# Group 1 of two ConvFFNs: the gate pair in other PSUM banks, and the token sums in another order

### Which function is being tuned?

```
def conv_ffn(h, prev, w_up, conv_w, w_down):
    up = h @ w_up                                   # (1024+32, 1024) @ (1024, 2*2816)
    gate, val = up[..., :D_FF], up[..., D_FF:]
    gate_c, new_prev = causal_conv(gate, prev, conv_w)   # depthwise, width 3
    return (jax.nn.silu(gate_c) * val) @ w_down, new_prev
...
    h = rms_norm(x, p['norm_ffn'][layer])
    f, cf = conv_ffn(h, ...)
    x = x + f
```

### What was edited?

In group 1 alone, the gate pair writes the banks that the value pair uses (b1=6, b3=7, b2=0, x0=1, x1=2, b4=3 instead of b1=0, b2=1, x0=2, x1=3, b3=4, b4=5). The wait on `gate1` moves from P1 to P6, the one on `hid1` from P5 to P4, and the first down product waits for `gx1` instead of `gC11`. In group 0, VectorE makes the first token sum, then runs `scale` and `hid` of tile 0, then the other sums, in the order TR1, T4, TR2 instead of TR1, TR2, T4. ScalarE rounds TR1 and TR2 after the split of the next weight block and `hid0`'s rounding. POOL makes the low part of TR2 after the early weight operands instead of before them.

```
-                def token_sums():
+                def token_first():
                     dv.wait_ge(*past(ft_hi[l], 4))
...
+                def token_others():
                     g = GAIN[q]
...
-                    for k in range(4):
-                        dv.scalar_tensor_tensor(out=TR[:, 2, k, :], ...)
                     dv.wait_ge(*past(ft_raw[l], 8))
                     for k in range(4):
                         dv.scalar_tensor_tensor(out=early_t4(k), ...)
+                    for k in range(4):
+                        dv.scalar_tensor_tensor(out=TR[:, 2, k, :], ...)
...
                 first_taps(0)
-                token_sums()
+                token_first()
                 scale(v0, 0, 0, ac0.at("smp0"))
                 hid(0, t0 + 2)
+                token_others()
                 gate(1, t0 + 3)
...
                                 if first:
-                                    if name == "P1":
+                                    if name == "P6":
                                         pe.wait_ge(*v0.at("gate1"))
-                                    if name == "P5":
+                                    if name == "P4":
                                         pe.wait_ge(*v0.at("hid1"))
...
-                    pair("g")
+                    pair("g", BANKS["v" if first else "g"])
...
-                            pe.wait_ge(*v.at(("gC11", "gC21")[o], i))
+                            pe.wait_ge(*v.at(("gx1" if first else "gC11", "gC21")[o], i))
...
-                def token_low(j, h):
+                def token_low(j, h, read):
                     pool.wait_ge(*past(ft_hi[l], h))
+                    pool.wait_ge(*past(ft_raw[l], read))
                     pool.tensor_tensor(TL[:, j], TR[:, j], TH[:, j].bitcast(F32), ALU.subtract).then_inc(ft_lo[l][0], 1)
...
-                pool.wait_ge(*past(ft_raw[l], 16))
-                for j in range(3):
-                    token_low(j, 5 + j)
+                token_low(0, 5, 8)
+                token_low(1, 6, 12)
                 early_operands("g", 0, 16)
+                token_low(2, 7, 16)
...
                 gated(ac0, 0, 0, v0.at("c0"))
-                for j in range(3):
-                    token_high(j, 4 * j + 4)
+                token_high(0, 4)
                 step(n + 1, 1, t0 + 2)
                 high(ac0, 0, v0.at("hid0"))
+                token_high(1, 8)
+                token_high(2, 16)
                 half_high("g", "A11", 0, past(raw[0], 16), (tile_done, t0 + 3))
...
-                act.wait_ge(*past(ft_raw[l], 16))
+                act.wait_ge(*past(ft_raw[l], 12))
```

More of the change, by code:

```diff
@@ L958, in hid @@
                     dv.tensor_tensor(tiled(TAPF[:, e, 0:TW]), pset(1), tiled(TAPF[:, e, 0:TW]), ALU.mult).then_inc(v0.sem, 1)
-                def token_sums():
+                def token_first():
                     dv.wait_ge(*past(ft_hi[l], 4))
+                    for k in range(4):
+                        dv.scalar_tensor_tensor(out=TR[:, 0, k, :], in0=chunk(X[:, k, :], 0), scalar=col(GAIN[q], k), in1=TR[:, 2, k, :],
+                                                op0=ALU.mult, op1=ALU.subtract).then_inc(ft_raw[l][0], 1)
+                def token_others():
                     g = GAIN[q]
-                    for k in range(4):
-                        dv.scalar_tensor_tensor(out=TR[:, 0, k, :], in0=chunk(X[:, k, :], 0), scalar=col(g, k), in1=TR[:, 2, k, :],
-                                                op0=ALU.mult, op1=ALU.subtract).then_inc(ft_raw[l][0], 1)
                     dv.wait_ge(*past(ft_raw[l], 4))
@@ L970, in token_sums @@
                                                 op0=ALU.mult, op1=ALU.add).then_inc(ft_raw[l][0], 1)
-                    for k in range(4):
-                        dv.scalar_tensor_tensor(out=TR[:, 2, k, :], in0=chunk(X[:, k + 4, :], 1), scalar=col(g, k + 4), in1=TR[:, 2, k, :],
-                                                op0=ALU.mult, op1=ALU.subtract).then_inc(ft_raw[l][0], 1)
                     dv.wait_ge(*past(ft_raw[l], 8))
@@ L977, in token_sums @@
                                                 op0=ALU.mult, op1=ALU.subtract).then_inc(ft_raw[l][0], 1)
+                    for k in range(4):
+                        dv.scalar_tensor_tensor(out=TR[:, 2, k, :], in0=chunk(X[:, k + 4, :], 1), scalar=col(g, k + 4), in1=TR[:, 2, k, :],
+                                                op0=ALU.mult, op1=ALU.subtract).then_inc(ft_raw[l][0], 1)
                 dv.wait_ge(fz[l], 1)
@@ L993, in group @@
                     i = g - 1
-                    bank = {x: {y: PS[:, BANKS[x][y], 0:CW] for y in BANKS[x]} for x in "gv"}
                     def op(name, out, in0, in1, how, *needs):
@@ L999, in op, with gate_chunk @@
                         dv.tensor_tensor(out, in0, in1, how).then_inc(v.sem, 1)
-                    def gate_chunk(e, b, x):
+                    def gate_chunk(e, b):
                         dv.wait_ge(*te.at(f"gX{e}", i))
@@ L1004, in gate_chunk @@
                         dv.tensor_tensor(GF[:, e, S0 + 4:TW + 4], PS[:, b, CW - DEC:CW], RSTD[:, S0:TW], ALU.mult).then_inc(v.sem, 1)
-                    b = bank["g"]
+                    first = isinstance(g, int) and g == 1
+                    gate_banks = BANKS["v" if first else "g"]
+                    b = {y: PS[:, gate_banks[y], 0:CW] for y in gate_banks}
                     op("gU2", gcol(0, 1), gcol(0, 0), b["b2"], ALU.add, te.at("gP6", i), ac.at("gs1", i))
-                    gate_chunk(0, BANKS["g"]["x0"], 0)
+                    gate_chunk(0, gate_banks["x0"])
                     op("gU3", gcol(1, 0), gcol(0, 0), b["b2"], ALU.add, te.at("gP7", i))
@@ L1012, in group @@
                     op("gC11", gcol(0, 0), b["b1"], chunk(RSTD, 0), ALU.mult, te.at("gP2", i))
-                    gate_chunk(1, BANKS["g"]["x1"], 1)
+                    gate_chunk(1, gate_banks["x1"])
                     op("gC12", gcol(0, 1), gcol(0, 1), b["b3"], ALU.subtract, te.at("gP3", i))
@@ L1020, in down_add @@
                         dv.wait_ge(*te.at(f"d{m}", i))
-                        if not (isinstance(g, int) and g == 1):
+                        if not first:
                             dv.wait_ge(add[q], g * 8 + (m - 15))
@@ L1031, in group @@
                     scale(v, 1, i, ac.at("smp1", i))
-                    b = bank["v"]
+                    b = {y: PS[:, BANKS["v"][y], 0:CW] for y in BANKS["v"]}
                     op("vU2", gcol(0, 1), gcol(0, 0), b["b2"], ALU.add, te.at("vP6", i), ac.at("vs1", i))
@@ L1599, in product @@
                 def product(x, name, op, bank, start, stop):
-                    out, slot = PS[:, BANKS[x][bank], 0:CW], SLOTS[x][op]
+                    out, slot = PS[:, bank, 0:CW], SLOTS[x][op]
                     for k, (rh, rl) in enumerate(token_operand(name)):
@@ L1610, in third_chunk @@
                 def third_chunk(x, ops, bank, i):
-                    out = PS[:, BANKS[x][bank], 0:CW]
+                    out = PS[:, bank, 0:CW]
                     for h, op in enumerate(ops):
@@ L1624, in group, with pair @@
                     first = isinstance(g, int) and g == 1
-                    def pair(x):
+                    def pair(x, banks):
                         for name, op, bank, start, stop in (("P1", "A11", "b1", True, True), ("P5", "S1", "b3", True, True), ("P6", "S2", "b2", True, True),
@@ L1653, in pair @@
                                 pe.wait_ge(*lo.at(x + op, i))
-                                product(x, name, op, bank, start, stop)
+                                product(x, name, op, banks[bank], start, stop)
                             else:
-                                third_chunk(x, ("A11", "A12") if name == "X0" else ("A21", "A22"), bank, i)
-                    pair("g")
+                                third_chunk(x, ("A11", "A12") if name == "X0" else ("A21", "A22"), banks[bank], i)
+                    pair("g", BANKS["v" if first else "g"])
                     pe.wait_ge(*(v0.at("lo1") if first else v.at("lo1", i - 1)))
@@ L1673, in group @@
                         mm.then_inc(te.sem, 1)
-                    pair("v")
+                    pair("v", BANKS["v"])
                 group(1)
@@ L2474, in group, with first_product @@
                     i = g - 1
-                    def first_product(x, needs):
+                    def first_product(x, bank, needs):
                         act.wait_ge(*te.at(x + "P1", i))
@@ L2479, in first_product @@
                             act.wait_ge(*need)
-                        act.activation(gcol(0, 0), PS[:, BANKS[x]["b1"], 0:CW], ACT.Copy).then_inc(ac.sem, 1)
+                        act.activation(gcol(0, 0), PS[:, bank, 0:CW], ACT.Copy).then_inc(ac.sem, 1)
                     def late_operands(x):
@@ L2486, in late_operands @@
                         half_high(x, "S4", i, te.at(x + "P7", i), lo.at(x + "sumS4", i))
```

(5 more changed lines are left out.)

### What does the profiler show before the change?

One profiled execution on the slowest core, in us unless ns is written; L12 is line 12 of the kernel. 1 busy time (PEld: TensorE's weight loads), 2 busy tenths in 40 slices (PEclk: granted clock), 3 DMA queues, 4 the chain that ended last, 5 costly groups with the idle time before them and its releaser, 6 DMA issues.

```text
span 2879.5 us, 45819 instructions
## 1 busy us (share of the span) xinstructions
PE 2795.7 (97%) x17569; PEld 2730.2 (95%) x17569; DVE 1729.9 (60%) x2297; ACT 927.9 (32%) x1663; POOL 1289.7 (45%) x802
## 2 busy tenths in 40 slices
PE   9999999999999999999999999999999999999997
PEld 9987799998999999999999999999999999999996
DVE  8867446555856556666564334555576566556665
ACT  6217644323522222222241111432352222222224
POOL 1106315211666666665552222522146666666654
PEclk9989999999999999999999999999999999999998
DMA  9274331110011111111111111111001111111111
GB/s 326 104 153 161 134 98 59 66 45 29 30 59 45 44 57 58 45 44 44 44 39 51 45 44 51 59 45 66 29 30 44 46 57 44 44 65 51 44 44 61
DMA packets 71161, 187.48 MB, mean 65 GB/s; under 512 B 7296, under 2 KB 28160, under 8 KB 69776
## 3 DMA queue, kind: packets, MB, share of 16 engines
q1 hardware_dynamic: 50944, 156.84, 15.5%
q10 hardware_dynamic: 20112, 29.19, 3.5%
HBM read 167.44 MB, written 21.59 MB: 66 GB/s over the span
## 4 chain that ended last, share of the span: by engine, by line
PE 87%; DVE 7%; ACT 3%; issue 1%; DMA 1%; SPq 0%; POOL 0%; ACTq 0%; DVEq 0%; POOLq 0%
PE PS L1142 21%; PE PS L1144 20%; PE PS L1143 20%; PE PS L1605 6%; PE PS L1607 6%; PE PS L1606 6%; PE PS L1291 2%; PE PS L1348 1%; PE PS L1491 1%; PE PS L1311 1%; PE PS L1339 0%; DVE XL L525 0%; DVE HL L834 0%; DVE XQL L822 0%; DVE XQL L828 0%
## 5 line engine op out<-in xcount | busy, mean ns | idle before, releaser
L1142 PE MATMUL PS<-XH,WH 128*128 128x352 f32 x2176 | 707.9, 325 | 8.7 <-DVE TAPF L958 3.1
L1144 PE MATMUL PS<-XH,WL 128*128 128x352 f32 x2176 | 700.5, 322 | 0.0
L1143 PE MATMUL PS<-XL,WH 128*128 128x352 f32 x2176 | 699.1, 321 | 0.0
L1912 POOL TENSOR_TENSOR WL<-WR,WH 128x1024 fp32r<-128x1024 f32 x91 | 226.3, 2487 | 865.5 <-ACT WH L2091 865.5
L1142 PE MATMUL PS<-HH,WH 128*128 128x352 f32 x1662 | 540.5, 325 | 14.8 <-DVE HL L942 9.6
L1144 PE MATMUL PS<-HH,WL 128*128 128x352 f32 x1662 | 534.2, 321 | 0.0
L1143 PE MATMUL PS<-HL,WH 128*128 128x352 f32 x1662 | 534.1, 321 | 0.0
L1142 PEld LDWEIGHTS PS<-XH,WH 128*128 128x128 f32 x2176 | 409.0, 188 | 14.2 <-issue 7.3
L1143 PEld LDWEIGHTS PS<-XL,WH 128*128 128x128 f32 x2176 | 409.9, 188 | 1.0
L1144 PEld LDWEIGHTS PS<-XH,WL 128*128 128x128 f32 x2176 | 410.1, 188 | 0.0
L1142 PEld LDWEIGHTS PS<-HH,WH 128*128 128x128 f32 x1662 | 313.1, 188 | 20.0 <-issue 11.8
(11 more groups left out here) (416 smaller groups left out, 5278.2 us busy)
## 6 DMA issues: line engine op xcount, KB each, us to landing
WR<-in_w SPq DMA_DIRECT2D x144, 512.0 KB, 3.6
LNV<-in_w SPq DMA_DIRECT2D x40, 512.0 KB, 3.4
RA<-in_w SPq DMA_DIRECT2D x40, 512.0 KB, 3.8
WK<-in_w SPq DMA_DIRECT2D x16, 512.0 KB, 5.0
XR<-in_x ACTq DMA_DIRECT2D x8, 528.0 KB, 6.9
X<-in_x SPq DMA_DIRECT2D x8, 528.0 KB, 7.6
out_y<-X SPq DMA_DIRECT2D x6, 704.0 KB, 3.3
WX<-in_w SPq DMA_DIRECT2D x8, 512.0 KB, 6.8
```

Of the source, the lines that this page charges most:

```text
L1142: pe.matmul(out, h, rh, start=start, stop=False)
L1143: pe.matmul(out, h, rl, start=False, stop=False)
L1144: return pe.matmul(out, l, rh, start=False, stop=stop)
L1912: pool.tensor_tensor(WL[:, s, :], WR[:, s, :], WH[:, s, :].bitcast(F32), ALU.subtract).then_inc(w_lo, 1)
```

### What were the times without the change?

| what | value |
| --- | --- |
| time, median of 3 runs | 2881.77 us (2878.69 to 2883.55) |
| profiled execution, its own time | 2881.1 us |
| its span | 2879.5 us |
| TensorE matmul (PE) busy | 2795.7 us, 97% |
| VectorE (DVE) busy | 1729.9 us, 60% |
| ScalarE (ACT) busy | 927.9 us, 32% |
| POOL (GpSimd) busy | 1289.7 us, 45% |
| share of PE in the chain that ended last | 87% (DVE 7%, ACT 3%) |
| mean granted TensorE clock | 0.987 of full speed |

### What was predicted before the run?

TensorE, 97% busy, was taken to bound the kernel; `hid1` 3 to 4 us earlier per layer, against 1.5 us for slow resumption, netted about 2 us in each of two layers, 4 in all: 2877.5 us, range 2868 to 2885.

### What happened to the run time?

Change in run time: +0.32%.

The changed kernel took 2889.13 us (median of 11 runs, 2884.21 to 2895.04), the kernel before 2880.17 us in the same runs (2876.93 to 2883.55). The ratio is 1.0032, 95% interval 1.0023 to 1.0040: slower by 9 us, 0.3%.

A forecast was written before the change was run, and what follows sets the result against it.

The forecast's parts named there:

- The 5.0 us stall that the new banks take away: At group 1's start of each ConvFFN, TensorE's 5.0 us wait on `hid1` ahead of P5 goes, but mostly moves.
- the stall moves to P7: In group 1, TensorE would stall some 5 us ahead of P7 instead, since P7 needs S3's low half.
- S2's sum being ready sooner: On POOL, S2's sum comes sooner; one ground for the estimate of `hid1` 3 to 4 us earlier per layer.
- the clock: TensorE resumes slowly after a stall; that loss, hidden before by S3's lateness, falls behind P7: an estimated 1.5 us per layer.
- `hid1` would come 3 to 4 us earlier: VectorE's chain for tile 1 is less held up by POOL, so `hid1` comes 3 to 4 us earlier per layer.
- the way to the other side: Token subtractions beside VectorE's token sums delay `gate1` and so `hid1` by 3 us a layer: 2888 us; chance of slower 0.10.
- The 1.6 us stall ahead of the fourth tile of group 0, on `hid0`: TensorE's 1.6 us wait on `hid0` goes, since `hid0` now runs ahead of three quarters of the token sums.

### Why was the prediction wrong?

The prediction was 2877.5 us, a gain of 4 us; the kernel took 2889.13 us, a loss of 9 us.

**The main cause.** The 5.0 us stall that the new banks take away was not what set the end of the stage. The product P7 needs the low half of the weight sum S3, which POOL makes only after `hid1` (VectorE's read of group 0's last value bank), its rounding on ScalarE and XL, the low half of the fourth token operand; so the wait moved from P5 to P7. TensorE now resumes there at a granted clock of 0.50 and 0.64 in the two layers, where the loss can no longer hide behind the wait for S3. With 20 unused matmuls in that stall the clock stayed at 1.00 and the loss fell from 0.32% to 0.12%; with S3's low half made ahead of XL the stall went and the kernel was within the noise of the one before (0.07%). With the banks changed alone the kernel took 2885.13 us against 2882.14, 0.12% slower: P7 began no later than before, after a stall of 4.6 us, and ran at a granted clock of 0.57 at first. The new order of the token sums adds to this by making S3's low half 2 us later; with the order changed alone the kernel was 0.09% slower (0.00 to 0.17%). In the traces the two parts lose 3.6 and 3.5 us up to the first down addition, summed over both layers, and the whole change 7.5 us.

**Right: the stall moves to P7.** It was foreseen that TensorE would wait for S3's low half ahead of P7. It stalls there 4.24 and 3.30 us, and in addition 5.0 us ahead of P6 for the low half of the weight sum S2. That one was not foreseen: the prediction counted on S2's sum being ready sooner, and it was, by 3.6 us, but ScalarE rounds it only behind tile 1's gate activation, which waited 6.69 us for VectorE's taps. It costs nothing as long as P7 is later still. With S3's low half made ahead of XL the stall ahead of P7 was gone and the kernel took 2882.77 us against 2882.14 us; the stall ahead of P6 then set when P7 began, so the change still won nothing.

**Right in kind, too small: the clock.** The loss behind P7 was put at 1.5 us per layer. P7 and P2 took 2.5 and 1.8 us longer than before; in layer 0 P7 ran at a granted clock of 0.50. With 20 unused matmuls run in the stall the clock stayed at 1.00 and the first down addition came 2.4 and 1.5 us sooner, although P7 began as late; the loss fell from 0.32% to 0.12%, each against the runs of the kernel before taken beside it.

**Wrong, and the step that turned the sign: `hid1` would come 3 to 4 us earlier.** The prediction's sum is a cost of 1.5 us a layer for the clock, 3 us in all, against 3 to 4 us a layer, some 7 us, that the new order gives. The first term came out near enough: with the banks changed alone the kernel was 3.0 us slower (1 to 6 us by the interval, so the closeness is in part luck). The second did not: with the order changed alone it was 1.2 us slower, where the sum had the order give 7. The sum counted one side of the overlap only, less of POOL's work beside tile 1's taps, and left the other side to a rival. The first side came: the scaling that starts the taps (L915) fell from 3.62 to 1.68 us. But POOL's subtractions, two of the three token subtractions among them, now ran beside VectorE's own token sums, whose twelve instructions behind `hid0` took 15.4 us (4.19 + 4.55 + 0.57 + 6.07) instead of some 6.3. `gate1` (the read of tile 1's gate bank) came 6.9 us later, and of that the taps gave back all but 0.64 us, by which `hid1` was late. Behind it the third token subtraction on POOL, moved there by the change, ran until 807.72 us, so that XL began 1.0 us later, and XL itself took 3.50 us instead of 2.46 beside VectorE's low half of tile 1 (2.97 instead of 1.26 us). S3's low half was 2.0 us later in layer 0 and 2.2 us in layer 1, where 3 to 4 us earlier had been counted on. No run divided these 2 us among `hid1`, the third subtraction and XL; that division is read from the trace alone.

**Half right: the way to the other side.** The prediction named the token subtractions beside the token sums, with `gate1` and `hid1` 3 us late a layer and 2888 us in all. The overlap and the size of the total came, the total in part by luck, for the path was another: `hid1` was 0.64 us late, and about half of the loss is the clock behind P7. With S3's low half ahead of XL, `gate1` and `hid1` were as late as in the changed kernel and nearly the whole loss was gone.

The 1.6 us stall ahead of the fourth tile of group 0, on `hid0`, did go, as foreseen: VectorE's `hid0` started 8.3 us sooner. It brought nothing, for the same reason: TensorE only arrived earlier at its waits for the low halves of S2 and S3, neither of which came sooner.

### What carries over to other kernels?

Before a stall is taken away, look for the next operand that the engine will need and when that is ready; if it comes as late as before, the stall moves on and nothing is won. The place of a stall has a price too: here the slow matmuls behind a 5 us stall cost nothing as long as a later wait hid them, and 2.5 and 1.8 us behind the last long wait, the one ahead of P7. Once that wait was taken away, the next stall ahead of it set the pace. When work of POOL and VectorE is moved in time, count what it newly runs beside, not only what it no longer disturbs.

### What did the runs show of the hardware that was not expected?

- In these traces VectorE's instructions with all their operands in SBUF slow down beside POOL, those with one operand in PSUM do not. Four token sums, with two long SBUF operands, took 2.07 to 2.08 us with POOL idle and 4.19 to 6.07 us beside its subtractions, and POOL's XL took 3.50 instead of 2.46 us beside VectorE's L942. The first read of a gate bank, PSUM and one SBUF operand, took 1.25 us at 780.23 us in the kernel before, in the midst of POOL's subtractions, and 1.26 us where POOL was idle. The Trainium skill ("GPSIMD Engine Reference", Specifications) says that POOL shares its SBUF interfaces with VectorE and that the contention is with instructions of two SBUF inputs or in a two-port mode; the rows with two SBUF operands agree. L915, with one long operand, was slowed as well (0.77 us with POOL idle, 3.62 us beside it); whether it runs in a two-port mode no row shows.
- A stall of 3.3 us was followed by a granted clock of 0.64 over the next 3.2 us (layer 1 of the changed kernel, ahead of P7), one of 4.24 us by 0.50 over 4.0 us. Twenty unused matmuls in the stall kept it at 1.00, and P7 began as late as without them (49.95 and 50.01 us after the first gate read, against 49.9 and 50.0).
